# GpSimd adds x1 to the last token group, and the scale is formed ahead of the sample's gate

## The diff under test

The add of x1 moves from VectorE to GpSimd, behind the last of GpSimd's accumulating stores: VectorE issues its four products with nothing between them, and GpSimd waits for product j, adds, and releases store j by a new semaphore `fr_y`. `rb4_scale(3)` moves ahead of the sample's product with its gate. The wait for x1's load moves from VectorE to GpSimd. Early in the kernel two loads (`blkm`, `mrep`) now count on the semaphore of `wsT_f` and `tri`, so VectorE waits for all four ahead of `WsT`.

```diff
-        e.dma_start(out=blkm[0:64, :], in_=blkmask_d).then_inc(ld_mrep, 16)
-        e.dma_start(out=mrep[0:64].rearrange("p a b -> p (a b)"), in_=mrep_d).then_inc(ld_mrep, 16)
+        e.dma_start(out=blkm[0:64, :], in_=blkmask_d).then_inc(ld_ws, 16)
+        e.dma_start(out=mrep[0:64].rearrange("p a b -> p (a b)"), in_=mrep_d).then_inc(ld_ws, 16)
...
         for j in range(4):
-            e.wait_ge(fr_c, 2 * j + 2)
+            e.wait_ge(fr_y, j + 1)
             e.dma_start(out=yT[512 * j:512 * j + 512, o:o + n].rearrange("(a p) t -> p a t", p=128),
                         in_=ACC[:, 4 * j:4 * j + 4, o:o + n]).then_inc(st_yl, 16)
...
                             in_=ACC[:, 2 * j:2 * j + 2, o:o + n], accum_op=ALU.add).then_inc(st_y, 16)
+        o, n = TAIL[3]
+        e.wait_ge(ld_xl, 16)
+        for j in range(4):
+            y_ = ACC[:, 4 * j:4 * j + 4, o:o + n]
+            e.wait_ge(fr_c, j + 1)
+            e.tensor_tensor(y_, y_, x1L[:, 4 * j:4 * j + 4, :], ALU.add).then_inc(fr_y, 1)
...
-        e.wait_ge(ld_ws, 32)
+        e.wait_ge(ld_ws, 64)
         e.tensor_tensor(WsT, wsT_f, tri.unsqueeze(1).broadcast_to([128, 8, 128]), ALU.mult).then_inc(ws_v, 1)
-        e.wait_ge(ld_mrep, 32)
...
         e.wait_ge(ff_sq, 64)
+        rb4_scale(3)
         sa = ACC[:, :, TP:TM].rearrange("p m (b t) -> p m b t", t=4)
         e.tensor_tensor(sa, sa, cf[:, :, 1:17].unsqueeze(3).broadcast_to([128, 16, 16, 4]), ALU.mult).then_inc(fr_s, 1)
-        rb4_scale(3)
         e.wait_ge(fr_s, 1)
         e.wait_ge(fr_f, 16)
         e.wait_ge(rb4_a, 8)
-        e.wait_ge(ld_xl, 16)
         o, n = TAIL[3]
         for j in range(4):
             y_ = ACC[:, 4 * j:4 * j + 4, o:o + n]
             e.tensor_tensor(y_, y_, RB4[:, o:o + n].unsqueeze(1).broadcast_to([128, 4, n]), ALU.mult).then_inc(fr_c, 1)
-            e.wait_ge(fr_c, 2 * j + 1)
-            e.tensor_tensor(y_, y_, x1L[:, 4 * j:4 * j + 4, :], ALU.add).then_inc(fr_c, 1)
```

More of the change, by code:

```diff
@@ L241, in build_program @@
     ld_ring = [sem("ld_ring%d" % i) for i in range(4)]
-    ld_ws, ld_mrep, ld_vg, ld_row, ld_W0 = sem("ld_ws"), sem("ld_mrep"), sem("ld_vg"), sem("ld_row"), sem("ld_W0")
+    ld_ws, ld_vg, ld_row, ld_W0 = sem("ld_ws"), sem("ld_vg"), sem("ld_row"), sem("ld_W0")
     ld_kvc, ld_vn = sem("ld_kvc"), sem("ld_vn")
@@ L277, in build_program @@
     ld_xl, st_yl = sem("ld_xl"), sem("st_yl")
-    fr_u, fr_s, fr_f, fr_c = sem("fr_u"), sem("fr_s"), sem("fr_f"), sem("fr_c")
+    fr_u, fr_s, fr_f, fr_c, fr_y = sem("fr_u"), sem("fr_s"), sem("fr_f"), sem("fr_c"), sem("fr_y")
     SSG = [(0, 512), (512, 512), (1024, 192)]
```

## What the kernel has to compute

```python
def rmsnorm(x, gain):
    x32 = x.astype(jnp.float32)
    y = x32 * lax.rsqrt(jnp.mean(x32 * x32, axis=-1, keepdims=True) + EPS)
    return (y * gain.astype(jnp.float32)).astype(x.dtype)

def trunk_layer(x, c, attend, ...):
    ...
    x = x + gt_m * rmsnorm(merged @ w_out, g_post_mix)
    h = rmsnorm(x, g_pre_ff) * (1 + sc_f) + sh_f
    f = jnp.square(jax.nn.relu(h @ w_ff1)) @ w_ff2
    x = x + gt_f * rmsnorm(f, g_post_ff)
    return x, k, v, v_rows
```

## Where the time went without the edit

| | |
|---|---|
| time, median of 3 runs (lowest to highest) | 1635.72 us (1631.51 to 1636.25) |
| profiled execution, its time / span of its slowest core | 1649.66 / 1647.3 us |
| spans of the 8 cores | 1616.2 to 1647.3 us |
| granted TensorE clock, cores (share of full speed) | 0.942 to 0.963 |
| busy, slowest core: PE / DVE / ACT / POOL | 1485.2 / 601.8 / 446.0 / 151.8 us |

### Profiler output for the unedited kernel

How to read it: one execution, slowest core, us unless ns; L and a number is a source line. 1 busy time by engine, 2 the same in 40 slices (tenths; PEclk the granted TensorE clock), 3 DMA queues, 4 the chain that set the end, 5 groups by cost and what they waited for, 6 DMA issues and landing times.

```text
span 1647.3 us, 32088 instructions; the slowest of 8 cores (1616.2 to 1647.3 us)
## 1 busy us (share of the span) xinstructions
PE 1485.2 (90%) x12020; PEld 874.6 (53%) x12020; DVE 601.8 (37%) x1492; ACT 446.0 (27%) x971; POOL 151.8 (9%) x189
## 2 busy tenths in 40 slices
PE   2356999998799989799999999999999999999984
PEld 1134888555655776554444444444444444444663
DVE  0043035446865346511012422423423323323457
ACT  2343123346665457611321011010010010010134
POOL 1000023101110000010000000000000000000033
PEclk9986889997599999899999999999999999999997
DMA  9999877889996659596354444453354444545259
GB/s 205 228 165 159 165 128 115 128 132 143 165 157 103 128 136 182 197 164 108 64 102 77 75 84 73 77 103 65 65 103 77 74 83 76 98 82 114 42 71 148
DMA packets 107701, 191.82 MB, mean 116 GB/s; under 512 B 10352, under 2 KB 27616, under 8 KB 107552
## 3 DMA queue, kind: packets, MB, share of 16 engines
q0 software_dynamic: 79936, 152.58, 58.2%
q1 hardware_dynamic: 27616, 37.20, 7.6%
HBM read 317.12 MB, written 18.31 MB: 204 GB/s over the span
## 4 chain that ended last, share of the span: by engine, by line
PE 79%; DMA 12%; DVE 4%; issue 3%; ACT 2%; POOL 0%; DVEq 0%; ACTq 0%; SPq 0%; POOLq 0%
PE ps L1521 29%; PE ps L1509 27%; DMA ring<-wada_u 8%; PE ps L1284 8%; PE ps L1421 5%; PE ps L1292 4%; DMA xc<-xT 2%; DMA fring<-wff_u 2%; PE ps L1196 1%; PE ps L1356 1%; PE ps L1534 0%; DVE S L715 0%; PE ps L1403 0%; DVE PTs L737 0%; PE ps L1381 0%
## 5 line engine op out<-in xcount | busy, mean ns | idle before, releaser
L1521 PE MATMUL ps<-HID,fring 128*128 128x512 bf16 (+3 forms) x3200 | 485.3, 313 | 0.0
L1521 PEld LDWEIGHTS ps<-HID,fring 128*128 128x128 bf16 x3200 | 253.7, 98 | 223.0
L1509 PE MATMUL ps<-MTA,fring 128*128 128x512 bf16 (+2 forms) x1600 | 272.1, 313 | 7.6 <-DMA fring<-wff_u 5.9
L1509 PE MATMUL ps<-GU,fring 128*128 128x512 bf16 (+2 forms) x1600 | 270.2, 312 | 0.0
L1131 ACT ACTIVATE rl<-ps 128x512 f32<-128x512 f32 (+2 forms) x200 | 86.1, 458 | 662.3 <-PE ps L1509 661.3
L873 DVE TENSOR_TENSOR ACC<-ps,ACC 128x512 f32<-128x512 f32 (+2 forms) x352 | 173.4, 516 | 237.9 <-PE ps L1521 237.0
L819 DVE TENSOR_TENSOR HID<-rl 128x512 bf16<-128x512 f32 (+2 forms) x192 | 93.0, 512 | 357.0 <-ACT rl L1131 357.0
L1509 PEld LDWEIGHTS ps<-MTA,fring 128*128 128x128 bf16 x1600 | 126.1, 98 | 123.5 <-issue 11.3
L1509 PEld LDWEIGHTS ps<-GU,fring 128*128 128x128 bf16 x1600 | 126.3, 98 | 116.3 <-issue 3.0
L1284 PE MATMUL ps<-ring,HT 128*128 128x256 bf16 (+1 forms) x1008 | 129.4, 298 | 2.2 <-ACT GU L960 2.2
L1284 PEld LDWEIGHTS ps<-ring,HT 128*128 128x128 bf16 (+1 forms) x1008 | 107.5, 108 | 22.8 <-issue 4.5
(11 more groups left out here) (207 smaller groups left out, 1209.1 us busy)
## 6 DMA issues: line engine op xcount, KB each, us to landing
fring<-wff_u POOLq DMA_DIRECT2D x64, 1024.0 KB, 8.8
ring<-wada_u POOLq DMA_DIRECT2D x40, 1024.0 KB, 16.4
ring<-win_u POOLq DMA_DIRECT2D x12, 1024.0 KB, 9.8
ring<-wout_u POOLq DMA_DIRECT2D x10, 1024.0 KB, 16.7
XT<-xT SPq DMA_DIRECT2D x16, 608.0 KB, 36.4
fring<-wada_u POOLq DMA_DIRECT2D x8, 1024.0 KB, 8.8
xc<-xT SPq DMA_DIRECT2D x16, 256.0 KB, 17.4
xc<-xT SPq DMA_DIRECT2D x32, 128.0 KB, 8.4
```

Source lines behind the costliest of these rows:

```text
L1509: i = e.matmul(ps[FBANK[(1, G)]][:, 0:n], w[:, kc, j % 2, :], tiles_of(MTA if kc < 8 else MTG, kc % 8, (o, n)), start=kc == 0, stop=kc == 15)
L1521: i = e.matmul(ps[FBANK[(2, G)]][:, 0:n], w[:, k8, (m % 4) * 128:(m % 4 + 1) * 128], HID[:, (g * 8 + k8) % 16, o:o + n], start=k8 == 0, st ...
```

## Forecast, written ahead of the run

VectorE alone was taken to set the end behind the last matmul; a stretch 0.2 us longer, less 1.1 us from the scale's order, gained 0.9 us. The forecast was 1635.3 us, between 1630.5 and 1640 us.

## Measured

The kernel needs nearly the same time, 0.19% more.

The kernel became slightly slower: 1637.74 us against 1634.45 us (medians of 20 runs each), ratio 1.0019 with a 95% interval of 1.0013 to 1.0026, which is 2.1 to 4.2 us. The medians here and in the experiments are of all executions, some of which ran in a slower state of the chip, while the ratios are formed without those, so a ratio is not the quotient of the two medians beside it.

The account below looks back on a forecast made before the run.

Parts of the forecast that it names:

- the path as one product and then four adds: Kernel's end: one VectorE product of 1.23 us, then four GpSimd adds of 2.24 us, 10.2 us against 9.96 us before.
- strongest way to slower: At the end, GpSimd's adds and VectorE's three remaining products take turns, adding 3 x 1.23 us: 1638.5 us; no separate chance given.
- turns at the memory: At the end, GpSimd's adds and VectorE's three remaining products alternate at the memory instead of overlapping, adding 3 x 1.23 us.
- The price of the add: GpSimd's add at the end: 1.01 us overhead on VectorE's 1.23 us, estimated 2.24 us; break-even 2.46 us.
- the sum beside it: End of the kernel: a stretch 0.2 us longer than before, less 1.1 us from the earlier first product, 0.9 us gained.
- The order of the scale: Behind the last matmul, the scale formed first puts the sample's product under ScalarE's functions; first product about 1.1 us earlier.
- the forecast of a small gain: For the whole kernel, 0.9 us gained at its end, with 1635.3 us predicted.
- the rival: At the end, adds and three remaining products take turns, adding 3 x 1.23 us: 1638.5 us; no separate chance given.
- the merged early loads: Early waits merge loads issued one behind the other, far ahead of their use; nothing counted for them.

## Afterwards

### Why the prediction was wrong

**Measured cause.** The kernel became slower by 0.19% (3.1 us; interval 2.1 to 4.2) because GpSimd's adds and VectorE's products, meant to run side by side, ran one behind the other. Where a product ran alone it took 1.22 us and an add alone 2.33 us; beside each other they took up to 3.36 and 3.32 us. The stretch from the first product to the last add grew from 9.96 to 13.41 us. With the one difference that the products read their scale from PSUM, the same overlap made neither engine wait: 1.22 and 2.33 us, a stretch of 10.62 us, and a time level with the kernel before (ratio 1.0000, 0.9989 to 1.0012).

**Which step failed.** The prediction laid the path as one product and then four adds of 2.24 us, 10.2 us, so that VectorE's other three products would be hidden behind GpSimd. The hiding was wrong: the three products lay on the path after all, 3 x 1.1 us, and 1.24 + 4 x 2.2 + 3 x 1.1 is 13.3 us, against 13.41 measured. The prediction had this as its strongest way to slower, at 1638.5 us or 2.8 us above before; that was the case that came, and it should have been the main line. What it called turns at the memory is narrower than that: the turns ended when one operand of the products came from PSUM. With the overlap thus made real, the path of one product and four adds took 10.62 us, 0.4 us above the forecast 10.2 us, so the rest of that sum is nearly right.

**The price of the add.** The forecast was 2.24 us and an add alone took 2.33, but the way to it through the rows was partly luck. It took an operation of GpSimd on 4 elements a partition, 1.01 us, for the smallest with two inputs, and laid that time on VectorE's 1.23 us as an overhead. The operation is a power (`ALU.pow` in the kernel) and not an add, and it is not the smallest; the trace before has another, of 2 elements on 64 partitions, at 0.69 us (count, busy us, mean ns, idle before):

```profile
L514 POOL TENSOR_TENSOR ssv<-ssv,mhalf 64x2 f32<-64x2 f32 x4 | 2.8, 689 | 7.9 <-DVE ssv L623 7.9
```

By the same sum this row would have given an add of 1.92 us, and a gain of about 2.2 us. The forecast of 1635.3 us also doesn't follow from the sum beside it, in which 0.9 us gained from 1635.72 us is 1634.8 us; the prediction doesn't say where the other 0.5 us come from.

**Why they took turns.** The Trainium skill ("SBUF — State Buffer", section "Who interferes with whom") states this case: a VectorE instruction with two SBUF inputs contends with a GpSimd instruction that reads SBUF, since its second input comes through a read interface that the two engines share, and one with at most one SBUF input, outside the modes that use both of VectorE's ports, does not. The traces agree with both halves: 3.36 us with the scale in SBUF, 1.22 us with it in PSUM. No run changed what the add reads, so GpSimd's side of the rule is not shown here. The same page of the Trainium skill (section "SBUF: two separate sides") calls the shared pair a lock held for a whole instruction and not a split of bandwidth; the ends of the operations, alternately 1.1 and 2.2 us apart, agree.

**The order of the scale.** About 1.1 us was forecast for forming the scale ahead of the sample's product. The traces show 0.95 us: from the start of this part to the first product 2.74 us before, 1.79 after. The step was right and slightly too large, since the sample's product starts 0.34 us behind the scale and now ends after ScalarE, 0.24 us ahead of the first product. With the adds back on VectorE and this order kept, the end was 0.88 us shorter than before, and the whole time could not be told from that of the kernel before (ratio 0.9996, 0.9984 to 1.0007).

**The net.** The end loses 3.45 us in the stretch and wins 0.95 us by the order, 2.5 us in all, inside the interval of the whole time (2.1 to 4.2 us). The remaining 0.6 us to the middle of that interval is not explained, and not told from zero.

**What held.** The time lay within 0.3%, to which 85% was given, and within the range; the forecast of a small gain did not hold. The range of 9.5 us is wide enough for the forecast gain and for the 2.8 us of the rival alike, so a time inside it says nothing for the mechanism. That the merged early loads cost nothing is borne out as far as the runs go: the kernel that keeps them and has the adds on VectorE is not measurably slower than before.

### What to carry to other kernels

Moving an elementwise operation from VectorE to GpSimd wins only as far as the two really overlap, so first look at what both read: with two SBUF inputs on the VectorE side the two took turns here, and the add, 2.33 us instead of 1.23, came on top. If one operand of the VectorE operation can come from PSUM, the overlap is real, but even then this stretch was longer than before (10.62 us against 9.96 us), because one product and four adds of 2.33 us in a row are more than eight operations of 1.23 us. The 0.95 us of the new order make up for it in the trace, and the time can't be told from that before. Where an operation shows a longer busy time only beside another engine's operation, suspect a wait that the profile counts as busy: here a product of 1.22 us was shown as 3.36 us.

### What the runs showed of the hardware

- A product with one operand in PSUM, repeated over four tiles, took 1.215 us, no more than from SBUF (1.218 us).
- The turns alternated here: while both engines had work, product and add came one by one, and neither got two in a row, with the same durations on all eight cores.
- Overlapping them still won 0.6 us over running all products first (13.41 against 14.01 us), though by their ends no two ran side by side. Of that, 0.16 us is GpSimd's start behind VectorE's last product, paid only without overlap; 0.33 us is from the adds (8.89 us by their ends against 9.22) and 0.11 us from the products (4.52 against 4.63).
